# Layer one's attention in ticks of two units, with scores in 64 by 64 blocks

### What is the reference?

```python
s_sel = jnp.einsum('bgrqd,bgqmd->bgrqm', qc, k_g) * SCALE
p_sel = masked_softmax(s_sel, (k_pos <= tq[:, None])[:, :, None])
o_sel = jnp.einsum('bgrqm,bgqmd->bgrqd', p_sel, v_g.astype(f32))
...
s_win = jnp.einsum('bgrqd,bgkd->bgrqk', qc, kwc) * SCALE
p_win = masked_softmax(s_win, w_mask)
o_win = jnp.einsum('bgrqk,bgkd->bgrqd', p_win, vwc.astype(f32))
...
o = g[..., 0:1] * o_cmp + g[..., 1:2] * unblock(o_sel) + g[..., 2:3] * unblock(o_win)
...
def rwkv7_step(state, inp):
    r_t, w_t, k_t, v_t, kk_t, a_t = inp
    sa = jnp.einsum('bhvk,bhk->bhv', state, -kk_t)
    state = (state * w_t[:, :, None, :] + sa[..., None] * (kk_t * a_t)[:, :, None, :]
             + v_t[..., None] * k_t[:, :, None, :])
    y = jnp.einsum('bhvk,bhk->bhv', state, r_t)
    return state, y
```

### What was edited?

A tick now holds both units of a pair, so that 34 ticks do work; the plan still counts 67 entries, of which the odd ones are empty. Each score matmul is cut by its 128 queries into two of 64, so that a pair has four in 64 by 64 blocks. On TensorE the order of a tick is the scores of pair k, the transposition of the first unit of pair k-1, the two reads of pair k-2, and the transposition of the second unit of pair k-1. ScalarE makes two copies and then two exponentials, VectorE two additions to the output behind one wait. The reads go to four places of their bank by turns, in place of one.

```diff
--- before.py
+++ after.py
...
+PAIRS = 32
...
             if what == "unit":
-                self.unit(pe, n)
+                if n % 2 == 0:
+                    self.unit(pe, n // 2)
             if what == "mix":
                 if n == 0:
                     pe.wait_ge(self.s_ac, 64)
@@ -1006,43 +1008,54 @@
                                            start=(j == 0), stop=(j == CMP_B // 2 - 1))
         mm.then_inc(self.s_h, 1)
 
-    def unit(self, pe, n):
-        nc, m, b, N = self.nc, self.m, self.b, 64
-        if n < N and n % 2 == 0:
-            h, t, kind = self.units[n]
-            if n == 0:
+    def unit(self, pe, k):
+
+        nc, m, b = self.nc, self.m, self.b
+        if k < PAIRS:
+            h, t, kind = self.units[2 * k]
+            if k == 0:
                 pe.wait_ge(self.s_rot, 6)
                 pe.wait_ge(*self.values)
                 pe.wait_ge(self.s_co, 4)
             else:
-                pe.wait_ge(self.s_ae, n)
-            for q, rows in enumerate(HALVES):
-                mm = nc.tensor.matmul(b[q][:, 0:P * (t + 1)], lhsT=m.ct[rows, CT_Q + h, t * P:t * P + P],
-                                      rhs=m.ct[rows, CT_KW if kind else CT_KS, 0:P * (t + 1)], start=True, stop=True)
+                pe.wait_ge(self.s_ae, 2 * k)
+            for half in HALVES:
+                for q, rows in enumerate(HALVES):
+                    mm = nc.tensor.matmul(b[q][half, 0:P * (t + 1)],
+                                          lhsT=m.ct[rows, CT_Q + h, t * P + half.start:t * P + half.stop],
+                                          rhs=m.ct[rows, CT_KW if kind else CT_KS, 0:P * (t + 1)], start=True, stop=True)
             mm.then_inc(self.s_as, 1)
-        u = n - 2
-        if 0 <= u < N:
-            h, t, kind = self.units[u]
-            pe.wait_ge(self.s_ae, u + 1)
-            if u >= 1:
-                pe.wait_ge(self.s_apt, u)
-            for j in range(t + 1):
-                mm = nc.tensor.transpose(b[2][:, P * j:P * j + P], m.pr[:, u % 4, P * j:P * j + P], self.k["ident"][:, :])
-            mm.then_inc(self.s_at, 1)
-        u = n - 3
-        if 0 <= u < N:
-            h, t, kind = self.units[u]
-            pe.wait_ge(self.s_apt, u + 1)
-            if u >= 1:
-                pe.wait_ge(self.s_ac, u)
-            at = 128 * kind + HD * (h // 4)
-            for j in range(t + 1):
-                mm = nc.tensor.matmul(b[3][:, 0:HD], lhsT=m.apt[:, u % 2, P * j:P * j + P], rhs=m.vt[:, j, at:at + HD],
-                                      start=(j == 0), stop=(j == t))
-            mm.then_inc(self.s_ao, 1)
+        if 0 <= k - 1 < PAIRS:
+            self.transposed(pe, 2 * (k - 1))
+        if 0 <= k - 2 < PAIRS:
+            self.read(pe, 2 * (k - 2))
+            self.read(pe, 2 * (k - 2) + 1)
+        if 0 <= k - 1 < PAIRS:
+            self.transposed(pe, 2 * (k - 1) + 1)
+
+    def transposed(self, pe, u):
+        h, t, kind = self.units[u]
+        pe.wait_ge(self.s_ae, u + 1)
+        if u >= 1:
+            pe.wait_ge(self.s_apt, u)
+        for j in range(t + 1):
+            mm = self.nc.tensor.transpose(self.b[2][:, P * j:P * j + P], self.m.pr[:, u % 4, P * j:P * j + P],
+                                          self.k["ident"][:, :])
+        mm.then_inc(self.s_at, 1)
+
+    def read(self, pe, u):
+        h, t, kind = self.units[u]
+        pe.wait_ge(self.s_apt, u + 1)
+        if u and u % 2 == 0:
+            pe.wait_ge(self.s_ac, u)
+        at, out = 128 * kind + HD * (h // 4), HD * (u % 4)
+        for j in range(t + 1):
+            mm = self.nc.tensor.matmul(self.b[3][:, out:out + HD], lhsT=self.m.apt[:, u % 2, P * j:P * j + P],
+                                       rhs=self.m.vt[:, j, at:at + HD], start=(j == 0), stop=(j == t))
+        mm.then_inc(self.s_ao, 1)
...
             if what == "unit":
-                u = n - 2
-                if 0 <= u < N:
-                    w = P * (self.units[u][1] + 1)
-                    act.wait_ge(self.s_at, u + 1)
-                    if u >= 2:
-                        act.wait_ge(self.s_ao, u - 1)
-                    nc.scalar.activation(m.apt[:, u % 2, 0:w], b[2][:, 0:w], ACT.Copy).then_inc(self.s_apt, 1)
-                if n < N:
-                    w = P * (self.units[n][1] + 1)
-                    act.wait_ge(self.s_amx, n // 2 + 1)
-                    if n >= 4:
-                        act.wait_ge(self.s_at, n - 3)
-                    nc.scalar.activation(m.pr[:, n % 4, 0:w], b[n % 2][:, 0:w], ACT.Exp, bias=m.amx[:, n:n + 1],
-                                         accum_out=m.ars[:, n:n + 1]).then_inc(self.s_ae, 1)
+                if n % 2 == 0:
+                    self.exponentials(act, n)
...
+    def exponentials(self, act, n):
+        nc, m, b, N = self.nc, self.m, self.b, 2 * PAIRS
+        for u in (n - 2, n - 1):
+            if 0 <= u < N:
+                w = P * (self.units[u][1] + 1)
+                act.wait_ge(self.s_at, u + 1)
+                if u >= 2:
+                    act.wait_ge(self.s_ao, u - 1)
+                nc.scalar.activation(m.apt[:, u % 2, 0:w], b[2][:, 0:w], ACT.Copy).then_inc(self.s_apt, 1)
+        for u in (n, n + 1):
+            if u < N:
+                w = P * (self.units[u][1] + 1)
+                act.wait_ge(self.s_amx, u // 2 + 1)
+                if u >= 4:
+                    act.wait_ge(self.s_at, u - 3)
+                nc.scalar.activation(m.pr[:, u % 4, 0:w], b[u % 2][:, 0:w], ACT.Exp, bias=m.amx[:, u:u + 1],
+                                     accum_out=m.ars[:, u:u + 1]).then_inc(self.s_ae, 1)
...
-            if what == "unit":
+            if what == "unit" and n % 2 == 0:
                 self.weights(dve, n)
...
     def weights(self, dve, n):
-        nc, m, b, N = self.nc, self.m, self.b, 64
-        if n < N and n % 2 == 0:
+        nc, m, b, N = self.nc, self.m, self.b, 2 * PAIRS
+        if n < N:
             h, t, kind = self.units[n]
             dve.wait_ge(self.s_as, n // 2 + 1)
             for q in range(2):
@@ -1215,21 +1234,24 @@
                 dve.wait_ge(self.s_am, n + q + 1)
                 ins = nc.vector.tensor_reduce(m.amx[:, n + q:n + q + 1], b[q][:, 0:P * (t + 1)], AX.X, ALU.max, negate=True)
             ins.then_inc(self.s_amx, 1)
-        u = n - 3
+        u = n - 4
         if 0 <= u < N:
             h, t, kind = self.units[u]
-            if u % 2 == 0:
-                dve.wait_ge(self.s_ae, u + 2)
-                nc.vector.reciprocal(m.ars[:, u:u + 2], m.ars[:, u:u + 2]).then_inc(self.s_ar, 1)
-                dve.wait_ge(self.s_ar, u + 1)
-                nc.vector.tensor_tensor(m.ars[:, u:u + 2], m.ars[:, u:u + 2],
-                                        m.gates[:, t, 3 * h + 1 + kind:3 * h + 14 + kind:12], ALU.mult).then_inc(self.s_ar, 1)
-                dve.wait_ge(self.s_ar, u + 2)
-            dve.wait_ge(self.s_ao, u + 1)
-            if kind:
-                dve.wait_ge(self.s_ac, u - 1)
-            nc.vector.scalar_tensor_tensor(out=m.o[:, t, h, :], in0=b[3][:, 0:HD], scalar=m.ars[:, u:u + 1],
-                                           in1=m.o[:, t, h, :], op0=ALU.mult, op1=ALU.add).then_inc(self.s_ac, 1)
+            dve.wait_ge(self.s_ae, u + 2)
+            nc.vector.reciprocal(m.ars[:, u:u + 2], m.ars[:, u:u + 2]).then_inc(self.s_ar, 1)
+            dve.wait_ge(self.s_ar, u + 1)
+            nc.vector.tensor_tensor(m.ars[:, u:u + 2], m.ars[:, u:u + 2],
+                                    m.gates[:, t, 3 * h + 1 + kind:3 * h + 14 + kind:12], ALU.mult).then_inc(self.s_ar, 1)
+            dve.wait_ge(self.s_ar, u + 2)
+        for u in (n - 4, n - 3):
+            if 0 <= u < N:
+                h, t, kind = self.units[u]
+                dve.wait_ge(self.s_ao, n - 2)
+                if kind:
+                    dve.wait_ge(self.s_ac, u - 1)
+                out = HD * (u % 4)
+                nc.vector.scalar_tensor_tensor(out=m.o[:, t, h, :], in0=b[3][:, out:out + HD], scalar=m.ars[:, u:u + 1],
+                                               in1=m.o[:, t, h, :], op0=ALU.mult, op1=ALU.add).then_inc(self.s_ac, 1)
 
 
 class Recurrent:
```

More of the change, by code:

```diff
@@ L1044, in scalar @@
     def scalar(self, act):
-        nc, m, b, N = self.nc, self.m, self.b, 64
+        nc, m = self.nc, self.m
         for what, n, i in self.order:
@@ L1053, in scalar @@
                 act.wait_ge(self.s_rot, 2)
-                nc.scalar.activation(m.plain[:, :], b[0][:, 0:CMP_H], ACT.Copy).then_inc(self.s_plain, 1)
+                nc.scalar.activation(m.plain[:, :], self.b[0][:, 0:CMP_H], ACT.Copy).then_inc(self.s_plain, 1)
             if what == "lift":
@@ L1057, in scalar @@
                 nc.scalar.activation(m.hid[:, :, :, :].rearrange("p v a c -> p a v c"),
-                                     b[0][:, CMP_H:2 * CMP_H].rearrange("p (a v c) -> p a v c", a=2, v=2)[:, :, :, 0:2 * CMP_N],
```

(1 more changed line is left out.)

### What does the profiler show before the change?

How to read it: one execution, slowest core, us unless ns; L and a number is a source line. 1 busy time by engine, 2 the same in 40 slices (tenths; PEclk the granted TensorE clock), 3 DMA queues, 4 the chain that set the end, 5 groups by cost and what they waited for, 6 DMA issues and landing times.

```text
span 1782.8 us, 28260 instructions
## 1 busy us (share of the span) xinstructions
PE 1725.7 (97%) x11634; PEld 1399.0 (78%) x11634; DVE 941.3 (53%) x1610; ACT 478.0 (27%) x1039; POOL 796.2 (45%) x607
## 2 busy tenths in 40 slices
PE   9999899999899999899999999999999999999999
PEld 7778678888667777677888888878776788888887
DVE  6785245666655376746666651233334456666311
ACT  3111123445232344414222220123221332222100
POOL 4444135200554223348555554553333666555542
PEclk9999999999999999999999999999999999999999
DMA  5223110000324022123322223222121223223222
GB/s 201 89 72 114 65 42 3 3 3 2 118 86 157 29 103 66 60 71 98 103 97 95 94 95 103 98 81 72 48 72 60 83 85 106 95 95 101 100 94 71
DMA packets 43646, 143.96 MB, mean 81 GB/s; under 512 B 5191, under 2 KB 7128, under 8 KB 43390
## 3 DMA queue, kind: packets, MB, share of 16 engines
q1 hardware_dynamic: 43518, 142.15, 24.0%
HBM read 139.50 MB, written 4.08 MB: 81 GB/s over the span
## 4 chain that ended last, share of the span: by engine, by line
PE 66%; DVE 3%; POOL 2%; ACT 1%; issue 1%; DVEq 0%; POOLq 0%; ACTq 0%
PE all_p_bank L216 20%; PE all_p_bank L218 19%; PE all_p_bank L217 19%; POOL b_wlo L196 1%; PE all_p_bank L2558 1%; PE all_p_bank L2345 1%; PE all_p_bank L2587 1%; PE all_p_bank L2321 1%; POOL b_sm L290 1%; PE all_p_bank L2575 0%; PE all_p_bank L2072 0%; PE all_p_bank L3055 0%; PE all_p_bank L3037 0%; PE all_p_bank L3050 0%; PE all_p_bank L2332 0%
## 5 line engine op out<-in xcount | busy, mean ns | idle before, releaser
L196 POOL TENSOR_TENSOR b_wlo<-b_raw,b_whi 128x512 fp32r<-128x512 f32 x470 | 627.5, 1358 | 688.9 <-DVE b_whi L181 686.4
L216 PE MATMUL all_p_bank<-b_hi,b_whi 128*128 128x512 f32 x1232 | 496.2, 403 | 8.3 <-issue 3.8
L218 PE MATMUL all_p_bank<-b_hi,b_wlo 128*128 128x512 f32 x1232 | 481.2, 391 | 0.0
L217 PE MATMUL all_p_bank<-b_lo,b_whi 128*128 128x512 f32 x1232 | 480.4, 390 | 0.0
L181 DVE CAST b_whi<-b_raw 128x1024 fp32r<-128x1024 f32 x238 | 188.7, 798 | 409.2 <-PE all_p_bank L218 393.5
L216 PEld LDWEIGHTS all_p_bank<-b_hi,b_whi 128*128 128x128 f32 x1232 | 231.7, 188 | 70.1 <-issue 20.4
L218 PEld LDWEIGHTS all_p_bank<-b_hi,b_wlo 128*128 128x128 f32 x1232 | 231.5, 188 | 49.4
L217 PEld LDWEIGHTS all_p_bank<-b_lo,b_whi 128*128 128x128 f32 x1232 | 231.9, 188 | 48.9 <-issue 4.1
L216 PE MATMUL all_p_bank<-f_mhi,b_whi 128*128 128x512 f32 x352 | 136.9, 389 | 0.0
L217 PE MATMUL all_p_bank<-f_mlo,b_whi 128*128 128x512 f32 x352 | 136.9, 389 | 0.0
L218 PE MATMUL all_p_bank<-f_mhi,b_wlo 128*128 128x512 f32 x352 | 136.9, 389 | 0.0
(11 more groups left out here) (459 smaller groups left out, 2566.5 us busy)
## 6 DMA issues: line engine op xcount, KB each, us to landing
b_raw<-in_w_up SPq DMA_DIRECT2D x88, 512.0 KB, 3.4
b_raw<-in_w_down SPq DMA_DIRECT2D x44, 512.0 KB, 3.4
b_raw<-in_w_in SPq DMA_DIRECT2D x32, 512.0 KB, 3.4
b_raw<-in_w_out SPq DMA_DIRECT2D x24, 512.0 KB, 3.4
b_raw<-in_w_gla SPq DMA_DIRECT2D x22, 512.0 KB, 3.4
b_raw<-in_w_diff SPq DMA_DIRECT2D x20, 512.0 KB, 3.4
b_raw<-in_w_mem SPq DMA_DIRECT2D x8, 512.0 KB, 3.4
all_x<-in_x SPq DMA_DIRECT2D x8, 256.0 KB, 5.2
```

What stands on the lines that cost most here:

```text
L196: ins = self.nc.gpsimd.tensor_tensor(self.lo[:, n % SLOTS, c], self.raw[:, n % RAWS, c], self.hi[:, n % SLOTS, c].bitcast(F32), ALU.subtract)
L216: nc.tensor.matmul(acc, lhsT=left[0], rhs=right[0], start=first, stop=False)
L217: nc.tensor.matmul(acc, lhsT=left[0], rhs=right[1], start=False, stop=False)
L218: return nc.tensor.matmul(acc, lhsT=left[1], rhs=right[0], start=False, stop=last)
```

### What were the times without the change?

| | |
|---|---|
| time, median of 3 | 1790.28 us (1787.99 to 1791.16) |
| the profiled execution: its own time | 1784.61 us |
| its span | 1782.8 us |
| TensorE (PE) busy | 1725.7 us, 97% |
| VectorE (DVE) busy | 941.3 us, 53% |
| ScalarE (ACT) busy | 478.0 us, 27% |
| GpSimd (POOL) busy | 796.2 us, 45% |
| mean granted TensorE clock | 0.992 |

### Did it help?

About level: a run takes 0.26% more time than it did.

| | before | after |
|---|---|---|
| time, median of 11 runs each, same chips | 1787.69 us | 1792.76 us (1789.1 to 1794.58) |
| the profiled execution: its own time | 1784.61 us | 1793.3 us |
| its span | 1782.8 us | 1791.5 us |

The ratio is 1.0026, with a 95% interval of 1.0016 to 1.0035: slower by about 5 us, where 4 us less were forecast (1786 us, taken from the 1790.28 us of three runs).

The account below looks back on a forecast made before the run. TensorE was taken as the limit in layer one's attention stretch: 8 to 11 us spared, less about 3 us for copies and 2 to 4 us for recurrence steps, sums to 4 us less: 1786 us, range 1775 to 1802 us.

Parts of the forecast that it names:

- the spared changes of shape: TensorE in the attention: one entry and exit spared per pair (0.15 to 0.2 us), score blocks 0.1 to 0.15 us; 8 to 11 us.
- the four quadrants run side by side: Scores in 64 by 64 blocks on TensorE: the four quadrants were expected to overlap, so streaming stays the same.
- The named way to a slower kernel: Scores on TensorE: second pair of quadrants runs behind the first, adding 17 us, about 1800 us; slower overall given 0.33.
- the wait for the first copy of a pair: Second transposition needs ScalarE's first copy; reads cover it for long units, leaving 0.1 to 0.25 us for short: about 3 us.
- the recurrence's steps cost 2 to 4 us more: Beside dependent chunk steps, a third of pairs: later ScalarE copies and adjacent recurrence steps cost 0.2 to 0.4 us each.
- the clock stays full: In layer one's attention stretch, TensorE was taken as busy throughout at a full clock; no loss of time was put on it.

### Why was the prediction wrong?

The main cause is the new order of the two units of a pair, which makes TensorE wait inside a stretch in which it had hardly waited. With the order alone, and the scores left in 64 by 128 blocks, the kernel took 1796.04 us, 0.47% more than before; with the blocks alone it took 1782.43 us, 0.27% less. Most of the order's loss hangs on one buffer: the weights have two places behind the transposition, so ScalarE may copy the first transposition of a pair only when the read of two units earlier is done, and the second transposition waits for that copy. With four places the changed kernel took 1785.62 us in place of 1792.76 us; in the old order the same four places won nothing (1783.42 us with them, 1782.43 us without).

Point by point:

- **That the spared changes of shape are worth 8 to 11 us: right in the main.** In the stretch of the attention (178.60 us before, 185.80 us after) TensorE's busy time fell from 173.99 to 171.31 us, though some 5 us of the latter come of the slower clock; without them the fall is about 7.7 us, and with four places about 10.4 us (to 167.03 us, 3.4 us of them clock). The blocks alone took 4.95 us off it, 0.15 us for each of 32 pairs, so that 2.8 to 5.4 us are left for the order, forecast at 5 to 6 us. The step from 64*64 blocks of the recurrence into scores costs 0.07 us beyond the last records now. Before the change a transposition came 0.61 us after the start of sixteen records of 64*64 blocks that pass in about 0.46 us, so some 0.15 us went into the change of shape. The Trainium skill says in "TensorEngine Tiling (Array Packing)", under Key Properties, that a change of tiling mode drains TensorE; the 0.15 us fit that.
- **That the four quadrants run side by side: right.** Four matmuls of 64*64 blocks and 512 columns held TensorE for 1.02 us, two of 64*128 for 1.06 us. The named way to a slower kernel, 17 us from quadrants one behind the other, did not come about.
- **That the wait for the first copy of a pair costs about 3 us, since the two reads cover the copy of a long unit: the step that failed first.** Only the second read can cover it, because the copy is released by the end of the first read, not by the transposition. TensorE stood for 5.8 us by the profile in 20 places, 0.17 to 0.47 us each, with long units as well; taking that release away gave back 7.1 us. The prediction counted the copy's length, and not the order in which its place comes free.
- **That the recurrence's steps cost 2 to 4 us more: too little in the trace, and worth little once the copies are mended.** Two dependent steps now follow each other with no attention between them, and ScalarE's copy for the second stands behind two exponentials. The pauses ahead of the products of `u` and `ds` in the chunks rose from 1.0 to 5.6 us in the trace, the longest 1.4 us. With the order of before from pair 18 of 32 on, they were 1.0 us again. But with four places already there, putting the old order back from that pair on won nothing in the median (1785.41 us against 1785.62 us), and about 1.4 us if the clock's loss is taken out of each execution. TensorE's idle time fell by 3.9 us with it, and its busy time rose by 3.3 us without the clock's loss, which fits the changes of shape that come back.
- **That the clock stays full: wrong in the trace of after, but not the cause of the loss.** The clock was taken as full because the 50 us read from the trace before showed 1.00. In the trace of after it fell in three places of the stretch: 0.67 from 375 to 380 us, 0.66 from 395 to 400 us and 0.83 from 420 to 430 us, about 1.7 us of time each, 5.1 us together; the stretch in the trace before had none. Over whole executions the difference is much smaller: the slower clock cost, by an estimate (span times the share of the clock that was missing), 19.2 us on the mean of 11 executions of the changed kernel and 18.5 us on that of 47 of the kernel before. With the clock's loss taken out, the spans are 1771.0 and 1766.8 us on the mean, so that about 4 of the 5 us stand without it.

The sum of the forecast was 8 to 11 us won, about 3 us lost to copies and 2 to 4 us to the recurrence's steps. The term that was mis-sized by most is the copies, at 7.1 us in place of 3; the order as a whole lost about 8 us by the ratio, where the forecast's terms for it come out at about nothing, and the blocks won nearly 5 us of that back. The stretch of the two traces became 7.2 us longer, 5.1 us of it clock; without the clock that is about 2 us, where all executions give 4 us, and where the other 2 us lie is open.

### What carries over to other kernels?

When two units are put together to spare changes of shape, go through every buffer that had one unit's time to come free: list for each the instruction that releases it and the one that needs it, in the new order, and not only their lengths. Where a bottleneck engine also carries a chain of dependent steps, the work that is moved out from between those steps was covering their waits. And try the parts of a change alone: here the half that seemed the smaller gain was the only gain (the scores in 64 by 64 blocks alone, 1782.43 us against 1786.7 us), and no kernel with the new order came below it in the median. Before two traces are compared at the level of a few microseconds, look at the granted clock of all executions: its loss moved single executions by more than this change did.

### What did the runs show of the hardware that was not expected?

TensorE's clock fell to half behind pauses of about 1 us: 1.11 us at 374.57 us, 1.07 and 0.60 us at 394.08 and 395.35 us, and 1.05 us at 425.88 us in the changed kernel. The last was ahead of the product of the recurrence's step `ds` (line 1421); the scores behind it ran at the lower level:

```profile
426.60 1.50 PE L1024 MATMUL all_p_bank<-l1c_ct 64*64 64x384 f32 x6
...
428.02 0.69 PE L1042 MATMUL all_p_bank<-all_ident,l1n_pr 128*128 128x128 f32 x2
```

The scores of 384 columns held TensorE from 426.39 to 428.02 us, 1.63 us, and the same shape at 388.88 us held it for 0.86 us. The granted clock of this window and of the two others:

```profile
375.00:380.00 5.00, 4.91 (x87) 3.87 (x84) 2.75 (x10) 1.47 (x6) 0.00 (x0) 0.67 0.00 0
395.00:400.00 5.00, 4.65 (x39) 3.04 (x39) 2.06 (x6) 0.70 (x2) 0.00 (x0) 0.66 0.01 2
420.00:430.00 10.00, 8.55 (x142) 6.43 (x138) 7.00 (x23) 3.99 (x15) 1.45 (x2) 0.83 0.01 2
```

The levels are 2.4 and 1.2 GHz, so 0.67 over 5 us costs about 1.7 us. Not each such pause does it: the 1.37 us ahead of line 1421 at 437.25 us were followed by a full clock (1.00 from 430 to 440 us), and so were the 1.07 us at 392.33 us in the kernel before, the same wait that stands at 394.08 us in the changed one. Nor does the same code always run at one level: some 740 us behind the stretch, where all kernels have the same code, the window from 1190 to 1210 us was granted 1.00 in the trace of the changed kernel with four places for the transposed weights, and 0.83 in that of the same kernel with the old order put back from pair 18 of 32 on.
